# A decoder trunk on eight cores: the pitch of the rows of every weight transfer and of x in memory

**Trace summary.** One profiled execution on the slowest core, in us unless ns is written; L12 is line 12 of the kernel. 1 busy time (PEld: TensorE's weight loads), 2 busy tenths in 40 slices (PEclk: granted clock), 3 DMA queues, 4 the chain that ended last, 5 costly groups with the idle time before them and its releaser, 6 DMA issues.

```text
span 1292.4 us, 11029 instructions; the slowest of 8 cores (1284.0 to 1292.4 us)
## 1 busy us (share of the span) xinstructions
PE 1123.8 (87%) x4680; PEld 502.0 (39%) x4680; DVE 283.0 (22%) x442; ACT 270.7 (21%) x434; POOL 8.8 (1%) x14
## 2 busy tenths in 40 slices
PE   4999999999899999999999999998998766776666
PEld 1344444444446444444444444465343221222221
DVE  3121112121211232222222222386441000000000
ACT  3312212211221122222222222365532000000000
POOL 0000000000000000000000000000000000000000
PEclk9999999999999999999999999999999889889999
DMA  9999999999999999999999999999999999999996
GB/s 292 337 343 341 343 340 340 346 340 339 344 341 339 341 342 344 336 343 343 340 342 339 342 342 340 342 316 341 342 343 341 342 340 340 342 342 338 341 342 238
DMA packets 45793, 435.16 MB, mean 337 GB/s; under 512 B 5088, under 2 KB 5552, under 8 KB 8112
## 3 DMA queue, kind: packets, MB, share of 16 engines
q1 hardware_dynamic: 45744, 434.45, 98.7%
HBM read 433.91 MB, written 0.52 MB: 336 GB/s over the span
## 4 chain that ended last, share of the span: by engine, by line
DMA 71%; PE 27%; DVE 0%; ACT 0%; issue 0%; SPq 0%; DVEq 0%
DMA raw<-weights 43%; DMA raw_late<-weights 20%; PE ps L1073 14%; PE ps L1089 8%; DMA raw_late<-w_out 6%; PE ps L1041 3%; DMA raw<-w_out 2%; PE ps L1026 1%; PE ps L1097 1%; ACT w_hi L538 0%; PE ps L1118 0%; DVE lo_late L721 0%; PE ps L1221 0%; PE ps L1134 0%; DVE w_lo L721 0%
## 5 line engine op out<-in xcount | busy, mean ns | idle before, releaser
L1073 PE MATMUL ps<-raw,own 128*64 128x512 f32 x1736 | 431.7, 611 | 59.0 <-DMA raw<-weights 56.6
L721 DVE TENSOR_TENSOR w_lo<-raw,w_hi 128x512 fp32r<-128x512 f32 (+1 forms) x234 | 182.7, 787 | 624.0 <-ACT w_hi L538 623.7
L538 ACT ACTIVATE w_hi<-raw 128x512 fp32r<-128x512 f32 (+1 forms) x234 | 163.5, 706 | 634.3 <-DMA raw<-weights 619.0
L1089 PE MATMUL ps<-w_hi,act 128*128 128x512 f32 x768 | 262.0, 422 | 0.5 <-DVE w_lo L721 0.3
L1089 PEld LDWEIGHTS ps<-w_hi,act 128*128 128x128 f32 x768 | 135.1, 195 | 170.7 <-DVE w_lo L721 112.3
L1073 PEld LDWEIGHTS ps<-raw,own 128*64 128x64 f32 x1736 | 103.7, 136 | 247.1 <-issue 151.1
L1089 PE MATMUL ps<-w_lo,act 128*128 128x512 f32 x384 | 150.9, 393 | 0.0
L1041 PE MATMUL ps<-w_hi,act 128*80 128x512 f32 x256 | 73.8, 410 | 12.9 <-DVE w_lo L721 8.9
L1089 PEld LDWEIGHTS ps<-w_lo,act 128*128 128x128 f32 x384 | 74.6, 194 | 14.0
L1073 PE MATMUL ps<-raw,nsa 128*64 128x512 f32 x160 | 43.3, 692 | 15.7 <-DMA raw<-weights 15.7
L1041 PEld LDWEIGHTS ps<-w_hi,act 128*80 128x80 f32 x256 | 36.2, 154 | 52.2 <-DVE w_lo L721 18.2
(11 more groups left out here) (145 smaller groups left out, 460.9 us busy)
## 6 DMA issues: line engine op xcount, KB each, us to landing
raw<-weights SPq DMA_DIRECT2D x192, 1280.0 KB, 19.8
raw<-weights SPq DMA_DIRECT2D x30, 2048.0 KB, 25.8
raw_late<-weights SPq DMA_DIRECT2D x20, 2048.0 KB, 26.1
raw<-weights SPq DMA_DIRECT2D x16, 1072.0 KB, 24.0
raw<-weights SPq DMA_DIRECT2D x16, 1024.0 KB, 18.8
raw_late<-w_out SPq DMA_DIRECT2D x6, 2048.0 KB, 27.1
raw<-w_out SPq DMA_DIRECT2D x6, 2048.0 KB, 26.7
x<-x_t SPq DMA_DIRECT2D x8, 512.0 KB, 19.8
```

The source lines that it names most:

```text
L538: a.activation(w_hi[:, hi_place(c)], within(raw, raw_late, *split_columns(c)), ACT.Copy).then_inc(hi_done, 1)
L721: v.tensor_tensor(within(w_lo, lo_late, *columns), within(raw, raw_late, *columns), up(w_hi[:, hi_place(c)]), ALU.subtract).then_inc(split ...
L1073: m = mm(ps[bank_rows(n), bank, :], tokens, rows[:, n * BANK:(n + 1) * BANK], start=k.first, stop=k.last)
L1089: m = mm(ps[:, KVBANK + t, :], act[:, t, k.kv_kt, :, half], w, start=(k.kv_kt == 0 and i == 0), stop=(k.kv_kt == KT - 1 and i == 2))
```

**Starting point.**

| | before |
|---|---|
| median of 3 runs | 1295.38 us (1295.27 to 1296.71) |
| profiled execution, its own time | 1294.13 us |
| its span, slowest core (core 0) | 1292.4 us |
| spans of the eight cores | 1284.0 to 1292.4 us |
| read from memory by core 0 | 433.91 MB |
| mean rate over the span | 336 GB/s |
| PE busy | 1123.8 us (87%) |
| DVE busy | 283.0 us (22%) |
| ACT busy | 270.7 us (21%) |
| mean granted clock of the cores | 0.973 to 0.980 |

**Computes.**

```python
def hybrid_layer(x, ...):
    h = rms_norm(x, norm_g)
    proj = h @ w_in                      # 4096 x 19504
    pool_u, pool_z, q, nsa_z, kc, vc, ks, vs, kw, vw, nsa_g, merge_g = jnp.split(proj, split_points(), axis=-1)
    pool_out = pool_mixer(pool_u, pool_w, pool_scale) * jax.nn.silu(pool_z)
    q = rms_norm(q.reshape(B, T, N_Q_HEADS, HEAD_DIM), q_norm_g)
    ...
    o = jax.vmap(nsa_sequence)(q, kc, vc, ks, heads(vs), kw, heads(vw), gates)
    nsa_out = o * jax.nn.silu(nsa_z)
    gm = jax.nn.sigmoid(merge_g.reshape(B, T, N_MERGE, D_MODEL) + merge_bias)
    y = gm[:, :, 0] * (pool_out @ w_pool_up) + gm[:, :, 1] * (nsa_out @ w_nsa_up)
    return x + (y.astype(x.dtype) @ w_out)
```

**Change tried.** A row that was w columns wide began w columns behind the row ahead of it. Now it begins behind it by a pitch: w rounded up to units of 64 columns (256 bytes), and then up to the next number of units that leaves 9 when it is divided by 16. Rows of 10,240 bytes (40 units), 8576 bytes and 8192 bytes are then 10,496 bytes (41 units) apart, rows of 16,384 bytes (64 units) 18,688 bytes (73 units), and rows of 4096 bytes, those of x among them, 6400 bytes (25 units). The columns between are zeros that no transfer reads. The number of transfers, their order, the bytes that they read and the places where they land stay as they were.

```diff
--- before.py
+++ after.py
@@ -173,7 +173,17 @@
 SENT_WIDTH = [sum(k.width for k in CHUNKS[FIRSTS[m]:FIRSTS[m + 1]]) for m in range(SENT)]
 SENT_IN = [m for m in range(SENT) for _ in range(COUNTS[m])]
 OUT_AT = FIRSTS.index(START[B_OUT])
-OFFSET = np.cumsum([0] + [P * w for w in SENT_WIDTH]).tolist()
+UNIT = 64
+
+
+def pitch(w):
+
+    units = -(-w // UNIT)
+    return UNIT * (units + (9 - units) % 16)
+
+
+PITCH = [pitch(w) for w in SENT_WIDTH]
+OFFSET = np.cumsum([0] + [P * w for w in PITCH]).tolist()
 
 
 def split_width(k):
@@ -448,7 +458,7 @@
 
     def source(m):
         rows, start = (weights, 0) if m < OUT_AT else (w_out, OFFSET[OUT_AT])
-        return rows[OFFSET[m] - start:OFFSET[m + 1] - start].rearrange("(p w) -> p w", p=P)
+        return rows[OFFSET[m] - start:OFFSET[m + 1] - start].rearrange("(p w) -> p w", p=P)[:, 0:SENT_WIDTH[m]]
 
     def tile_range(b, first):
 
@@ -471,8 +481,10 @@
 
         @block.sync
         def _(sp):
+            x_flat = x[:].rearrange("p k t -> p (k t)")
+
             def load_x(i):
-                sp.dma_start(x[:, i * XK:(i + 1) * XK, :], x_t[i]).then_inc(x_landed[i], 16)
+                sp.dma_start(x_flat[:, i * XK * T:(i + 1) * XK * T], x_t[i, :, 0:XK * T]).then_inc(x_landed[i], 16)
 
             load_x(0)
             sp.dma_start(vec[:], small).then_inc(vec_landed, 16)
@@ -1311,7 +1323,9 @@
         return np.concatenate(columns, axis=1)
 
     def sent(m, of):
-        return np.concatenate([of(k) for k in CHUNKS[FIRSTS[m]:FIRSTS[m + 1]]], axis=1).ravel()
+        rows = np.zeros((P, PITCH[m]), np.float32)
+        rows[:, 0:SENT_WIDTH[m]] = np.concatenate([of(k) for k in CHUNKS[FIRSTS[m]:FIRSTS[m + 1]]], axis=1)
+        return rows.ravel()
 
     weights = np.concatenate([sent(m, chunk) for m in range(OUT_AT)])
     half_cols = D // HALVES
@@ -1326,7 +1340,9 @@
     x_ts = []
     for g in range(GROUPS):
         turned = np.roll(x, HALO - OWN * g, axis=0).T.reshape(X_PIECES, XK, P, T)
-        x_ts.append(np.ascontiguousarray(turned.transpose(0, 2, 1, 3)))
+        rows = np.zeros((X_PIECES, P, pitch(XK * T)), np.float32)
+        rows[:, :, 0:XK * T] = turned.transpose(0, 2, 1, 3).reshape(X_PIECES, P, XK * T)
+        x_ts.append(rows)
     tabs = [tables(g) for g in range(GROUPS)]
 
     in_maps = []
```

**Outcome.** New time over old: 1.0026, so close to no change.

The changed kernel takes 1297.56 us (median of 31 runs), the kernel before 1295.24 us (31 runs beside them). Medians hold some disturbed executions; the ratio to the kernel before, which leaves those out, is 1.0026, with a 95% interval of 1.0017 to 1.0034. That is 2.2 to 4.4 us of 1295.24, small and clear of noise.

A forecast was written before the change was run, and what follows sets the result against it. The prediction took the transfers, at 341 to 342 GB/s, to bound the kernel nearly from end to end. From 1295.4 us, with nothing removed or added, it took 1 us for a chance-weighted gain: 1294.3 us, range 1281 to 1303 us.

The forecast's parts named there:

- a gain of about 1 us: Whole kernel: 1295.4 us, nothing less and nothing more, with 1 us taken off for the small chance-weighted gain.
- Transfers bound the kernel, so only their rate can move the end: Whole kernel: one queue's packets fill 98.7% of the engines' span; transfers are 71% of the chain of waits.
- 3.7 us for each GB/s: Steady stretches: 1 GB/s more or less is 0.3% of about 1270 us, some 3.7 us.
- The trace holds a test of the order of addresses: Steady stretches: rows 40 units apart at 342 and 341 GB/s, 64 apart at 341, so crowded beginnings cost nothing.
- possible gain of 7 to 14 us: Transfer rate: if both old patterns lose equally to crowding, 2 to 4 GB/s gained, to about 1284 us; faster: 0.32.
- The way to the slower side: Transfer rate: gaps and finer boundaries break up memory service, 2 GB/s lost, about 1303 us; chance of slower 0.20.
- the flawed test: Steady stretches: the comparison of rows 40 and 64 units apart, read as a ceiling that address order doesn't set.

**Why the prediction was wrong.**

The forecast was a gain of about 1 us, with nothing put down for where the rows begin; the change cost 3.4 us (0.26% of 1295.24). The main cause of the measured outcome is that three rows in four now begin on boundaries finer than 1024 bytes, the finest 256 bytes, where nearly all rows began on multiples of 2048 bytes or more. Shifting all weights by 256 bytes, with rows back to back as before, cost 0.26% (0.07 to 0.44) on the chip where the whole change cost 0.25% (0.12 to 0.37), and 0.14% (-0.03 to 0.31) on another, 0.20% (0.07 to 0.33) in the mean; shifting them by 64 bytes cost 1.30% (1.08 to 1.51). Gaps with boundaries kept at 2048 bytes and more cost -0.03% (-0.21 to 0.14), and gaps with another spacing on boundaries of 1024 bytes 0.04% (-0.08 to 0.16). That finer boundaries cost, and more at 64 bytes than at 256, is shown. That the 256 bytes carry all of the change's 0.26%, rather than most of it, is not: each of these intervals is about as wide as the effect, and the spread of the beginnings over 16 places and the new pitch of x (1% of the bytes) were never run without the 256-byte boundaries.

Point by point:

- **Transfers bound the kernel, so only their rate can move the end.** Right. Packets, bytes and the queue's share of 98.7% stayed, and the rate from 300 to 700 us fell from 341 or 342 to 340 GB/s on all cores. The mean of the eight cores fell by 1.25 GB/s there and by 0.75 from 1000 to 1250 us; at the forecast's 3.7 us for each GB/s that is 3 to 5 us, and the ratio says 3.4 us.
- **The trace holds a test of the order of addresses: rows 40 units apart and rows 64 units apart run equally fast, so the rate is a ceiling that addresses don't set.** This is the step that failed: on it the forecast put the cost of the new beginnings at nothing, and it measured 3.4 us. It failed in two ways. Both old patterns begin on coarse boundaries, 2048 bytes or more, so their equality says nothing on boundaries of 256 bytes, which is what the change introduced. And the two patterns also differ in the length of the row: with the 10,240-byte rows put 48 units apart, all at one place modulo 16 units, and the 16,384-byte rows 80 units apart, the kernel took 1304.32 us, 0.48% more (0.30 to 0.65) than the kernel before on that chip. With 56 and 80 units nothing measurable was lost. So the spacing of 10,240-byte rows can cost, which the forecast had ruled out from rows of another length; at 40 units no run shows such a cost.
- **A likeliest gain of nothing, with a possible gain of 7 to 14 us from spreading the beginnings.** No gain was found: spread over four places on boundaries of 1024 bytes the ratio was 1.0004 (0.9992 to 1.0016), and a gain of 7 us would be 0.9946.
- **The way to the slower side: rows without their neighbour right behind them and finer boundaries break up what the memory serves, 2 GB/s, 1303 us.** The finer boundaries are the right mechanism, at about half the size. The missing neighbour is not seen to be part of it: with 4096 bytes between rows nothing measurable was lost. This way was given a chance of 0.20, too little against 0.48 for no change, because the forecast had let the flawed test speak on it.

In its steady stretches the kernel before streams at 341 to 342 GB/s with a DMA share of 1.00, so a slower rate shows at the end at once. The Trainium skill, "HBM Reference", section "Specifications (TRN2)", says that the two cores of a pair share one memory and get about 358 GB/s each when both stream. The trace's 341 to 342 GB/s in the steady stretches lie 5% below that figure; no run here let one core stream alone.

The shift by 64 bytes cost 1.30% of the whole time. A rule of the Trainium skill fits that in direction: "DMA: Bandwidth & Descriptors", section "How a descriptor splits into AXI transactions", says that a read which starts off a multiple of 256 bytes begins with the piece from the boundary below, of which a part is fetched in vain. By it a row of 10,240 bytes takes 41 pieces instead of 40 (+2.5%) and one of 16,384 bytes 65 instead of 64 (+1.6%), an estimate from that page; counted in its beats of 32 bytes, 322 instead of 320 (+0.6%) and 514 instead of 512 (+0.4%). The trace does not bear the rule out as the cause: by either count the narrow rows should lose more, and against beginnings on 1024 bytes on the same chip they lost 0.6% of their rate (340.8 to 338.6 GB/s), the wide rows 1.4% (342.5 to 337.9). The rule makes no difference for starts on multiples of 256 bytes, so the change's 0.26% needs another cause, as does the shift by 256 bytes (mean ratio 1.0020). Why a coarser boundary is faster stays open, and so does the boundary between 256 and 1024 bytes at which the cost ends; no kernel on boundaries of 512 bytes was run.

**What to carry to other kernels.**

Where DMA transfers fill a kernel's whole time, keep the beginning of each row on a boundary of 1024 bytes or more; padding to an odd number of 256-byte units gives that up to cure a crowding that the trace may not have. Gaps were free with rows of 10,240 bytes 11,264 or 14,336 bytes apart, and cost 0.48% with 12,288, so a new spacing has to be measured, coarse boundary or not. Before two stretches of a trace are read as a test, check that they differ in the property that the change touches, and in nothing else; and a difference of 0.2% needs many runs on the same chip, since one trace of the same kernel on another chip moved by more.

**What the runs showed of the hardware that had not been expected.**

- Starting every row 64 bytes off costs 1.3% (1309.28 us against 1293.07) though each row is 40 or 64 times longer than 256 bytes. The 16,384-byte rows lose more of their rate than the 10,240-byte ones (1.4% against 0.6%, compared with beginnings on 1024 bytes), and so they do with 64 bytes of gap against 4096 bytes of gap (342.0 to 337.6 GB/s, 340.3 to 337.8).
- In the kernel shifted by 64 bytes the queue's share of the engines' span falls to 96.6%, from 98.7% in the kernel before and 98.5 to 98.8% in the three other traces on the same chip, and the DMA share from 1000 to 1250 us to 0.97. On the slowest cores that is 1262 us with a packet under way of 1306.7, against 1276 of 1292.4: the packets themselves take no longer, and the whole loss is time in which engines show no packet (44 us instead of 17). With the change itself the share stays at 98.7%, and the time with a packet grows by 3 us. Why the two differ wasn't found.
- Rows of 10,240 bytes at a pitch of 12,288 bytes run at 337 to 339 GB/s, at 14,336 bytes at 340 to 341 on the same chip; rows of 16,384 bytes run at 340 to 344 GB/s at 20,480 bytes, though they too all begin at one place modulo 16 units.
- The same kernel, the one before the change, took 1297.81 us on one chip and 1293.07 us on another, 0.37% apart, more than the effect studied.
